# One pass over the tiles: scan in one lane, MLP, attention and second MLP in the other

**Profiler page.** How to read it: one execution, slowest core, us unless ns; L and a number is a source line. 1 busy time by engine, 2 the same in 40 slices (tenths; PEclk the granted TensorE clock), 3 DMA queues, 4 the chain that set the end, 5 groups by cost and what they waited for, 6 DMA issues and landing times.

```text
span 5147.8 us, 78209 instructions; the slowest of 8 cores (5123.5 to 5147.8 us)
## 1 busy us (share of the span) xinstructions
PE 4179.0 (81%) x24624; PEld 2096.2 (41%) x24624; DVE 2261.0 (44%) x4297; ACT 1896.7 (37%) x4442; POOL 591.6 (11%) x956
## 2 busy tenths in 40 slices
PE   5858868868878878878878877777888889888888
PEld 3424434434434434434434433333344444343443
DVE  3535435435435444444444433434444443535442
ACT  3524424424424434434433432323233333333321
POOL 2211211111111111111111110011000000000000
PEclk9979979989989989989989988989999999999999
DMA  7856863364464354355355357398755737374565
GB/s 164 189 179 154 192 235 122 128 213 132 128 200 154 119 192 164 119 185 183 111 185 185 119 189 213 128 264 197 238 173 179 234 127 254 123 246 147 191 227 205
DMA packets 262172, 911.80 MB, mean 177 GB/s; under 512 B 33072, under 2 KB 43440, under 8 KB 261744
## 3 DMA queue, kind: packets, MB, share of 16 engines
q1 hardware_dynamic: 244736, 845.06, 49.3%
q0 software_dynamic: 17040, 61.74, 7.9%
HBM read 839.96 MB, written 129.50 MB: 188 GB/s over the span
## 4 chain that ended last, share of the span: by engine, by line
PE 61%; DVE 11%; issue 9%; DMA 9%; ACT 6%; POOL 2%; SPq 1%; DVEq 0%; ACTq 0%; POOLq 0%
PE ps L359 24%; PE ps L379 18%; PE ps L431 5%; PE ps L443 4%; DMA sb_hbuf<-h 3%; ACT arena L861 2%; DMA sb_hbuf<-x 2%; DVE sb_mr L1170 2%; DMA wbf<-sb_wB 2%; PE ps L582 1%; DMA sb_wB<-wbf 1%; DVE arena L1186 1%; DVE sb_hbuf L983 1%; ACT sb_junk L694 1%; ACT sb_rl L920 1%
## 5 line engine op out<-in xcount | busy, mean ns | idle before, releaser
L359 PE MATMUL ps<-sb_uTB,sb_wB 128*128 128x512 bf16 x4096 | 1047.9, 404 | 31.2 <-DVE sb_hbuf L983 31.2
L379 PE MATMUL ps<-sb_wB,sb_aT 128*128 128x512 bf16 x4096 | 1016.8, 397 | 54.2 <-DMA sb_wB<-wbf 26.3
L1261 DVE TENSOR_TENSOR sb_aT<-sb_rl,ps 128x512 bf16<-128x512 bf16 x512 | 350.7, 686 | 894.1 <-ACT sb_rl L920 893.6
L359 PE MATMUL ps<-sb_uTA,sb_wA 128*128 128x512 bf16 x2688 | 667.9, 397 | 22.3 <-ACT arena L781 20.8
L379 PEld LDWEIGHTS ps<-sb_wB,sb_aT 128*128 128x128 bf16 x4096 | 406.2, 102 | 536.8 <-issue 145.7
L359 PEld LDWEIGHTS ps<-sb_uTB,sb_wB 128*128 128x128 bf16 x4096 | 411.5, 103 | 518.5 <-issue 149.1
L920 ACT ACTIVATE sb_rl<-ps 128x512 bf16<-128x512 f32 x512 | 303.3, 598 | 529.1 <-PE ps L359 524.9
L976 DVE SCALAR_TENSOR_TENSOR ps<-ps,sb_rsp,sb_wpost 128x512 f32<-128x512 f32 x256 | 180.7, 751 | 696.6 <-POOL sb_rsp L1305 696.5
L359 PEld LDWEIGHTS ps<-sb_uTA,sb_wA 128*128 128x128 bf16 x2688 | 267.6, 101 | 346.7 <-issue 90.8
L694 ACT ACTIVATE sb_junk<-ps 128x512 bf16<-128x512 f32 x256 | 149.0, 596 | 691.2 <-PE ps L379 691.2
L861 ACT ACTIVATE arena<-ps,sb_negm 128x256 bf16<-128x256 f32 x512 | 235.4, 471 | 449.0 <-DVE sb_esk L1175 435.6
(11 more groups left out here) (141 smaller groups left out, 4994.2 us busy)
## 6 DMA issues: line engine op xcount, KB each, us to landing
sb_wB<-wbf SPq DMA_DIRECT2D x704, 512.0 KB, 4.4
sb_wA<-wbf SPq DMA_DIRECT2D x446, 512.0 KB, 4.8
sb_hbuf<-h SPq DMA_DIRECT2D x128, 512.0 KB, 7.8
h<-sb_hbuf SPq DMA_DIRECT2D x96, 512.0 KB, 6.8
sb_hbuf<-x SPq DMA_DIRECT2D x64, 512.0 KB, 6.6
sb_wB<-wstream POOLq DMA_DIRECT2D x64, 512.0 KB, 9.3
wbf<-sb_wB SPq DMA_DIRECT2D x64, 512.0 KB, 9.9
sb_wA<-wstream POOLq DMA_DIRECT2D x50, 512.0 KB, 9.5
```

The source lines that it names most:

```text
L359: m = e.matmul(bk, w3[:, f, j * 128:(j + 1) * 128], uT[:, f, :], start=(f == 0), stop=(f == 7))
L379: m = e.matmul(bk[c, half], src[:, f, c * 128:(c + 1) * 128], w3[:, kk, half * 512:(half + 1) * 512], start=(f == 0 and not extra), stop=( ...
L1261: a_set.inc(e.tensor_tensor(aT[:, fc, :], rl[fc % 2], ps.ap(("up", m, fc)), ALU.mult), (m, fc))
```

**Old kernel.**

| what | value |
|---|---|
| time, median of 3 runs | 5157.58 us (5156.87 to 5436.69) |
| profiled execution, its own time | 5149.4 us |
| its span on the slowest core | 5147.8 us (cores 5123.5 to 5147.8) |
| TensorE matmul busy | 4179.0 us (81%) |
| VectorE, ScalarE, GpSimd busy | 2261.0, 1896.7, 591.6 us (44%, 37%, 11%) |
| mean granted TensorE clock | 0.905 to 0.907 on the eight cores |
| DMA | 911.80 MB, mean 177 GB/s |

**Task.**

```python
def reference(x, ...):
    h = x                                     # per core 4096 x 1024
    for i in range(2):
        u = rms_norm(h, mix_pre_norm[i])
        mix = ssd_mixer(u, ...) if i == 0 else swa_sink_attention(u, ...)
        h = h + rms_norm(mix, mix_post_norm[i])
        f = sqrelu_mlp(rms_norm(h, ffn_pre_norm[i]), mlp_w_up[i], mlp_w_down[i])
        h = h + rms_norm(f, ffn_post_norm[i])
    return h

def sqrelu_mlp(u, w_up, w_down):              # 1024 -> 4096 -> 1024
    return square(relu(u @ w_up)) @ w_down
```

**Modification.** Lane A now runs the scan of 8 tiles only. Lane B runs, for each tile, the first MLP, attention and the second MLP one after another (24 items, `item % 3`), one tile behind lane A, in a single pass of 9 slots. The norm at the end of an MLP or attention stage of lane B therefore feeds lane B itself; lane B gets its own buffers for normalised rows (`ub`, `ssa`, `rsa`). The scan's buffers are no longer in an arena but stand alone, and the attention's buffers lie in `aT`, the MLP's activations; what attention carries from tile to tile (`Vt`, `ktail`, the bias rows) stands outside. Lane A's weight ring has 3 buffers instead of 5. The post-norm weights of lane B are loaded anew for every item, and the split of the output bias into three bf16 rows moves to the start.

```diff
-NITEM = 2 * NT
+NITEM = 3 * NT
 WU = 2048
-NA, NB = 5, 5
+NA, NB = 3, 5
...
-        ub = [sb("ub%d" % i, [DM], BF16) for i in range(2)]
+        ub = {lane: [sb("ub%s%d" % (lane, i), [DM], BF16) for i in range(2)] for lane in "AB"}
...
-        aT = sb("aT", [32, T], BF16)
+        aT_t = es.enter_context(nc.sbuf_tensor("sb_aT", [128, 32 * T], BF16))
+        aT = aT_t[:].rearrange("p (a b) -> p a b", a=32)
...
         def units(lane):
-            for k in range(NITEM):
-                if lane == "A" and k < NT:
+            for item in range(NT if lane == "A" else NITEM):
+                if lane == "A":
                     yield from range(U_SSD, U_SSD + 32)
                     for _ in range(2):
                         yield from range(U_OUT, U_OUT + 8)
-                elif lane == "A":
+                elif item % 3 == 1:
                     yield from range(U_Q, U_Q + 6)
                     for _ in range(2):
                         yield from range(U_O, U_O + 4)
                 else:
-                    yield from range(U_UP[k // NT], U_UP[k // NT] + 16)
+                    layer = item % 3 // 2
+                    yield from range(U_UP[layer], U_UP[layer] + 16)
                     for _ in range(2):
-                        yield from range(U_DN[k // NT], U_DN[k // NT] + 16)
+                        yield from range(U_DN[layer], U_DN[layer] + 16)
+
+        def makes_u(lane, item):
+
+            return lane == "A" or item % 3 < 2
+
+        def lane_of(key):
+            return "A" if key[0] == "a" else key[1]
+
+        def before(key):
+
+            if key[0] == "a":
+                k = key[1]
+                return ("b", "A", k - 2) if k >= 2 else ("a", 0)
+            lane, item = key[1:]
+            if lane == "A":
+                return ("a", item + 1) if item + 1 < NT else ("b", "A", item - 1)
+            return ("b", "B", item - 1 if item % 3 else item - 2)
...
             def attention(k):
-                E.wait_ge(ut_set, (("a", k), 3))
+                E.wait_ge(ut_set, (("b", "B", k - 1), 3))
                 for b in range(4):
-                    w3 = weights("A", 8)
+                    w3 = weights("B", 8)
                     for j in range(2):
-                        gemm("A", ("q", k, 2 * b + j), (q_set, (k, 2 * b + j)), uTA, w3, j)
+                        gemm("B", ("q", k, 2 * b + j), (q_set, (k, 2 * b + j)), uTB, w3, j)
                         if j:
-                            weights_done("A")
-                        yield
-                w3 = weights("A", 8)
+                            weights_done("B")
+                        yield
+                w3 = weights("B", 8)
                 for j in range(2):
-                    gemm("A", ("k", k, j), (k_set, (k, j)), uTA, w3, j)
+                    gemm("B", ("k", k, j), (k_set, (k, j)), uTB, w3, j)
                     if j:
-                        weights_done("A")
-                    yield
-                w3 = weights("A", 8)
+                        weights_done("B")
+                    yield
+                w3 = weights("B", 8)
                 for p in range(2):
                     job = ("v", k, p)
-                    bk = ps.take(E, "A", job, (kv_dve, (k, "V", p)))
+                    bk = ps.take(E, "B", job, (kv_dve, (k, "V", p)))
                     for cc in range(2):
                         c = 2 * p + cc
                         for f in range(8):
-                            m = e.matmul(bk[:, cc * 256:(cc + 1) * 256], uTA[:, f, c * 128:(c + 1) * 128], w3[:, f, :],
+                            m = e.matmul(bk[:, cc * 256:(cc + 1) * 256], uTB[:, f, c * 128:(c + 1) * 128], w3[:, f, :],
                                          start=(f == 0), stop=(f == 7))
                     pe.inc(m, job)
                     if p:
-                        weights_done("A")
-                    yield
-                yield from turns(groups(k), pre(k + 1) if k + 1 < NITEM else iter(()))
-                yield from project("A", k, aoT, 4, True)
+                        weights_done("B")
+                    yield
+                yield from groups(k)
+                yield from project("B", k, aoT, 4, True)
...
             def lane_a():
                 slot_of["A"] = 0
@@ -662,14 +684,17 @@
                 E.wait_ge(ind_in, 0)
                 yield from pre(0)
                 yield from dt_product(0)
-                for k in range(NITEM):
-                    slot_of["A"] = k
-                    yield from (ssd(k) if k < NT else attention(k))
+                for t in range(NT):
+                    slot_of["A"] = t
+                    yield from ssd(t)
 
             def lane_b():
                 for m in range(NITEM):
-                    slot_of["B"] = m + 1
-                    E.wait_ge(ut_set, (("b", m), 3))
+                    slot_of["B"] = m // 3 + 1
+                    if m % 3 == 1:
+                        yield from attention(m)
+                        continue
+                    E.wait_ge(ut_set, (("b", "B", m - 1) if m % 3 else ("b", "A", m // 3), 3))
                     for b in range(16):
...
                 E.wait_ge(*arrived)
                 if c >= 2:
                     E.wait_ge(pe, ("ut", key, c - 2))
-                elif key != ("a", 0):
+                elif key not in (("a", 0), ("b", "B", 0)):
                     E.wait_ge(pe, ("ut", before(key), c + 2))
-                ssa_set.inc(e.activation(ub[c % 2], hb, AF.Square, scale=1.0 / 32.0, accum_out=ssa[:, c:c + 1]), (key, c))
+                lane = lane_of(key)
+                ssa_set.inc(e.activation(ub[lane][c % 2], hb, AF.Square, scale=1.0 / 32.0, accum_out=ssa[lane][:, c:c + 1]), (key, c))
...
             def attention(k):
+                E.wait_ge(pe, ("o", "B", k - 1, 1))
+                if k == 1:
+                    E.wait_ge(init_v, "zeros")
+                else:
+                    E.wait_ge(kv_dve, (k - 3, "tail"))
+                kv_dve.inc(e.tensor_copy(kT[:, :, 0:128], ktail), (k, "kT"))
...
-                        if lane == "A":
-                            pre_chunk(("b", item), c, hbuf[c % 2], (post_set, (lane, item, c, 1)))
+                        if makes_u(lane, item):
+                            pre_chunk(("b", lane, item), c, hbuf[2 * ln + c % 2], (post_set, (lane, item, c, 1)))
                         yield
...
-            def new_post_weights(ln, item):
-
-                if item == NT:
-                    E.wait_ge(post_set, ("AB"[ln], NT - 1, 3, 1))
-                    wp_in[ln].inc(e.dma_start(out=wpost[ln], in_=wp_d[2 + ln]), 1, 16)
+            def new_post_weights(item):
+
+                if item:
+                    E.wait_ge(pn_mul, ("B", item - 1, 3, 1))
+                wp_in[1].inc(e.dma_start(out=wpost[1], in_=wp_d[1 + item % 3]), item, 16)
```

More of the change, by code:

```diff
@@ L183, in build @@
         mhalf = sb("mhalf", [4], F32)
-        ssa, rsa = sb("ssa", [4], F32), sb("rsa", [4], F32)
+        ssa = {lane: sb("ssa" + lane, [4], F32) for lane in "AB"}
+        rsa = {lane: sb("rsa" + lane, [4], F32) for lane in "AB"}
         ssp = [sb("ssp%d" % i, [2, 2], F32) for i in range(2)]
@@ L215, in carve @@
             return ap
[L218 to L235, removed]
+        ynT = sb("ynT", [16, T], BF16)
+        zs = sb("zs", [NCH, 256], BF16)
+        xraw = sb("xraw", [4, T + 8], BF16)
+        xcB = sb("xcB", [3, T], BF16)
+        xcC = [sb("xcC%d" % i, [T], BF16) for i in range(2)]
+        xbt = sb("xbt", [NCH, 384], BF16)
+        xdt, xw = sb("xdt", [NCH, 256], BF16), sb("xw", [NCH, 256], BF16)
+        DI = sb("DI", [4, 128], BF16)
+        Eb = [sb("Eb%d" % i, [T], F32) for i in range(2)]
+        Gm = sb("Gm", [T], F32)
+        MT = sb("MT", [4, T], BF16)
+        yi = [sb("yi%d" % i, [512], F32) for i in range(2)]
+        yg = sb("yg", [NCH, 256], BF16)
+        rhsG, lhsG = sb("rhsG", [4 * T], BF16), sb("lhsG", [4 * 128], BF16)
+        dc = sb("dc", [T], F32)
+        csp = sb("csp", [3, T], BF16)
+        dt_t, cum_t, ecum, dte, ecl, clS = [sb(name, [NCH, 32], F32)
+                                             for name in ("dt_t", "cum_t", "ecum", "dte", "ecl", "clS")]
+        diagc = sb("diagc", [NCH, 32], F32)
         atmp = yi[0]
-        off[0] = 0
+        Vt = sb("Vt", [NCH + 1, 256], BF16)
+        ktail = sb("ktail", [2, 128], BF16)
+        bo3 = sb("bo3", [DM], BF16)
         qT = carve([8, T], BF16)
@@ L341, in pre_chunk @@
             def pre_chunk(key, c):
-                bk = ps.take(E, "A", ("ut", key, c), (ut_set, (key, c))).bitcast(BF16)
+                lane = lane_of(key)
+                bk = ps.take(E, lane, ("ut", key, c), (ut_set, (key, c))).bitcast(BF16)
                 E.wait_ge(u_set, (key, c))
                 for f in range(8):
-                    m = e.transpose(bk[:, f * 128:(f + 1) * 128], ub[c % 2][:, f * 128:(f + 1) * 128], ident_b)
```

(101 more changed lines are left out.)

88 lines of the change are left out of this document (31 added, 57 removed).

**Forecast.** TensorE was taken to bound the kernel, busy 4179.0 of 5147.8 us. The terms summed as 5157.6 - 165 - 90 - 60 + 65 + 50 + 20 = about 4980 us, stated as 4970, range 4850 to 5130.

**Outcome.** New time over old: 1.0491, so slower.

The changed kernel is slower: 1.0491 times the time before, with a 95% interval of 1.0446 to 1.0536. Its profiled execution took 5410.19 us against 5149.4 us, 261 us more; the forecast was 4970 us. Some executions of both kernels were slower, with one die or both at a lower clock, and the ratio leaves them out.

A forecast was written before the change was run, and what follows sets the result against it.

The forecast's parts named there:

- 165 of the 223 us of scan waits go: TensorE's waits for the scan's chain on VectorE, 104.7 + 94.7 + 23.8 us: more filler between dependent steps saves 165 us.
- 90 us fewer waits for normalised rows: TensorE's waits for normalised rows at stage ends, 202 us: about half as many slot ends saves 90 us.
- 60 us back from low clock: Matrix time running at a low clock, weakest in the scan slots' last third (0.83): some 60 us saved.
- Attention's waits grow by 65 us: Attention groups beside the scan, which also loads VectorE, and denser than before: their wait of 165.2 us grows by 65.
- 50 us for the last tile alone: The last tile's attention and MLPs run with nothing beside them: costs about 50 us.
- 20 us in the first slot for three weight buffers: Lane A has three weight buffers instead of five in the first slot, without lane B to cover loads: costs about 20 us.
- The strongest rival that the prediction named: Scan and attention stall each other, the 165.2 us wait triples, scan waits stay: about 5300 us; slower by over 2%: 0.12.

**Why the prediction was wrong.**

**Main cause.** Attention's 16 softmax groups per tile were moved from beside the second MLP, whose matmuls fill much of their waits, to beside the scan, which fills almost none. With the groups left out of both kernels (scores, softmax and products skipped, all the rest kept), the changed one takes 4710.0 us and the one before 4724.9: the whole slowdown of 261 us hangs on the groups. They cost 700 us in the new place, 88 per tile, and 425 in the old, 53 per tile: 275 us more.

**The step that failed.** The forecast took any work in the other lane for filler, and this failed in two places. It charged 65 us for the groups' waits beside the scan, where 275 us were measured. And it counted 165 + 90 + 60 us of gain from longer slots and fewer slot ends, less 70 us for the last tile and the weight buffers, so 245 us from all the rest of the new order. Without the groups that rest gained 15 us, 4724.9 to 4710.0. The two misses are about equal, 210 and 230 us. The split holds as far as the two parts add; without the groups the scan also has less beside it.

**How it costs.** A group is a chain: scores on TensorE, row maximum on VectorE, exponential on ScalarE, transposes, a copy on VectorE, products. With the order changed so that hardly any scan step falls between them, a tile's 16 groups take 90 us for 25 us of matrix columns (columns over 2.4 GHz): 65 us of TensorE are lost. Beside the second MLP they took 132 us with 90 us of columns: 42 lost. Beside the scan, 114 us with 50 us of columns: 64 lost. Set against the runs without groups, the MLP hid 37 of the 90 us (90 less the 53 per tile that the groups cost there) and the scan 2. This takes their chain to be as long in the kernel before, where they were never run alone.

The density of scan steps does not change that. With the scan held out of the groups the kernel took 5451 to 5484 us, and with 33 us of scan columns between the groups instead of 25 it took 5439 to 5446 and again lost 65 us per tile. Both orders were slower than the changed kernel (1.061 and 1.057 times the kernel before, against 1.049).

Part of this is the function table of ScalarE. Scan and attention in one stretch made 245 loads of 1.283 us out of 129, and some stand in the chain of the groups. With the scan's SiLU replaced by the identity, so that the table is never swapped, the changed kernel gained 136 us and the kernel before about 50, so the swaps are worth about 87 of the 261 us. The Trainium skill, "ScalarE: Activation LUTs", section "What ACT_TABLE_LOAD costs", gives about 1283 ns for one load, the same for every set; the trace agrees, with 1283 ns on every load. With no swap left the groups beside the scan still lost 55 us per tile against 42 beside the MLP. But 55 is 10 less than the 65 that they lose alone: the scan does fill some gaps, and the swaps take about as much back.

The rest shows in idle time and in the clock. TensorE's granted clock was 0.95 in the groups' stretch beside the MLP, 0.81 beside the scan and 0.52 with nothing beside them, where nearly all of it runs at the lower level of 1.2 GHz. The busy time beyond full speed was 15, 27 and 28 us, the idle time 27, 37 and 36. The Trainium skill, "TensorE: Matmul & The Clock Gate", section "What's actually happening", says that the low rate is the default and that activity releases it; these three stretches, with 90 us of columns in 132, 50 in 114 and 25 in 90, agree in their order. No run changed the clock alone, so its share is an account and not a test.

Why the scan's 25 us of columns hide no more than 10 us of the loss with the swaps gone (65 to 55), when the MLP's 65 us of columns hid 23 (65 to 42), is not settled; whether 65 us of scan columns would do what the MLP's did was not tried.

**Point by point.**

- *165 of the 223 us of scan waits go, since the scan has more filler.* Wrong. Over the whole span these waits were 247 us before and 298 after. Even with the groups left out of both kernels they fell only from 247 to 195. One wait of 13.0 us stands in each of the five steady slots (1093 to 4291 us), some 23 us behind the attention groups, in the seventh of the scan's eight groups:

```profile
PE ps L518 <- DVE sb_S L1080: 13.0, 1, 13.0
```

There VectorE, in its fixed order, first does the norm behind attention's output projection, and waits 4.6 and 1.8 us for GpSimd in it, before it comes to the scan's state. With the groups left out, or with the scan held out of them, no scan wait of this kind is longer than 3.2 us.

- *90 us fewer waits for normalised rows, as half the slot ends go.* Right in sign, half in size, and not for the reason given: 278.7 us over the span became 162.4 + 75.0 = 237 us, 41 less. Without the groups they grew from 270 to 359 us. Lane B now has stage ends of its own that feed it, and 162 of the 237 us stand there; what lowered the waits with the groups in place is open.
- *60 us back from low clock.* Wrong in sign with the groups, where TensorE's busy time rose by 97 us, since the weak third of the scan slots was replaced by a weaker stretch. Without the groups it fell by 44 us, from 3885.9 to 3841.7.
- *Attention's waits grow by 65 us.* As a number of idle time nearly right, by luck: the wait that it named, for the products, fell from 186.5 to 142.1 us, while the scores' wait for ScalarE rose from 7.4 to 91.0. All the groups' waits together went from 206 to 264 us, 58 more. The term counted only idle time that the trace names. That the same waits between fewer columns come with a lower clock, and that the hiding behind the MLP's columns is lost, had no term.
- *50 us for the last tile alone.* Under-sized with the groups: the last 447.9 us hold two MLPs and one attention tile, as the last 353.0 us before did; 95 more. Without the groups it was right: 365.0 against 311.5 us, 54 more.
- *20 us in the first slot for three weight buffers.* Right: its end moved from 362 to 381 us.

The strongest rival that the prediction named, two long chains in one order that stall each other, was what happened, at 5410 rather than its 5300 us; it was given too small a chance. Its picture of the mechanism was off: the wait of the products did not triple (186.5 to 142.1 us), the loss spread over new waits on ScalarE, the 13.0 us behind the groups and the clock.

In sums: the first slot gives 19 us, the last stretch 95, and the seven slots between 147 (4579.9 us against 4433.3). A steady one takes 640 us against 396 + 228 = 624 before, so about 80 of the 147 lie in the five steady ones; the rest lies in the first and the last of the seven (712 and 670 us) and was not taken apart further.

**What to carry to other kernels.**

Before moving a latency chain next to other work, compare what the two neighbours give in its gaps: matrix columns at full clock per microsecond of the stretch, here 90 in 132 against 50 in 114, not the length of the slot. A neighbour that is itself a chain over the same engines was poor filler here, and where both call on ScalarE count the function tables that would take turns. When a wait row is re-sized for a new order, add what the lower clock does to the busy time around it. And a wait does not go because its slot grows longer: leaving the costly part out of both kernels showed that the expected gain of 245 us was only about 15.

**What was not expected of the hardware.**

TensorE's busy time is no measure of its work at changing density: the same 25 us of group columns showed as 53.5 us busy in 90 us, at a granted clock of 0.52, with no wait longer than 2.1 us in the stretch. And the table loads cost less than their sum: 116 more of them, 149 us of ScalarE, moved the time by about 87 us (75 to 100).
